# Two of the 31 convolution taps moved to TensorE as matmuls with diagonal weights that begin the PSUM sum of the odd taps

**Profiler page.** One profiled execution on the slowest core, in us unless ns is written; L12 is line 12 of the kernel. 1 busy time (PEld: TensorE's weight loads), 2 busy tenths in 40 slices (PEclk: granted clock), 3 DMA queues, 4 the chain that ended last, 5 costly groups with the idle time before them and its releaser, 6 DMA issues.

```text
span 2816.5 us, 32188 instructions
## 1 busy us (share of the span) xinstructions
PE 2600.8 (92%) x12212; PEld 2045.9 (73%) x12212; DVE 1243.6 (44%) x1689; ACT 869.6 (31%) x1274; POOL 871.2 (31%) x437
## 2 busy tenths in 40 slices
PE   7999669999989989899699999999899999999996
PEld 5877357767667767677577767788688888888884
DVE  6999763454444344433454455455432121121123
ACT  5555432234434334334233233222322010010111
POOL 2988542222211212211122211122233232323232
PEclk9999889999989999989789999999999999999998
DMA  3111201111111101101111111132011111111111
GB/s 118 46 47 46 78 23 66 47 44 35 28 35 28 36 27 35 36 26 30 26 49 47 50 43 38 32 92 60 30 45 49 49 46 52 45 52 45 52 45 67
DMA packets 104540, 130.02 MB, mean 46 GB/s; under 512 B 71544, under 2 KB 74616, under 8 KB 104440
## 3 DMA queue, kind: packets, MB, share of 16 engines
q1 hardware_dynamic: 30096, 107.27, 11.9%
q10 hardware_dynamic: 74344, 21.29, 3.9%
HBM read 117.85 MB, written 4.39 MB: 43 GB/s over the span
## 4 chain that ended last, share of the span: by engine, by line
PE 75%; DVE 10%; issue 5%; ACT 4%; DMA 2%; ACTq 2%; POOL 1%; DVEq 0%; SPq 0%; POOLq 0%
PE ps_A L490 32%; PE ps_B L490 27%; PE ps_C L729 2%; PE ps_B L564 2%; PE ps_C L587 2%; PE ps_D L587 2%; PE ps_A L676 1%; PE ps_C L692 1%; POOL ta L425 1%; DMA kT<-k_in 1%; PE ps_C L510 1%; PE ps_D L692 1%; DMA stats_dram<-st 1%; PE ps_D L510 1%; PE ps_B L676 1%
## 5 line engine op out<-in xcount | busy, mean ns | idle before, releaser
L407 POOL CAST w_hi<-w_raw 128x1024 fp32r<-128x1024 f32 x162 | 174.0, 1074 | 1771.2 <-issue 904.6
L400 POOL TENSOR_TENSOR w_lo<-w_raw,w_hi 128x1024 fp32r<-128x1024 f32 x188 | 483.3, 2571 | 61.1 <-ACT w_hi L974 48.1
L490 PE MATMUL ps_A<-HA_hi,w_hi 128*128 128x512 f32 x960 | 312.9, 407 | 47.6 <-POOL HA_lo L449 23.4
L490 PE MATMUL ps_A<-HA_lo,w_hi 128*128 128x512 f32 x960 | 300.3, 394 | 0.0
L490 PE MATMUL ps_A<-HA_hi,w_lo 128*128 128x512 f32 x960 | 299.9, 394 | 0.0
L490 PE MATMUL ps_B<-HA_hi,w_hi 128*128 128x512 f32 x832 | 274.9, 412 | 6.2 <-DVE G L1477 3.3
L490 PE MATMUL ps_B<-HA_lo,w_hi 128*128 128x512 f32 x832 | 261.1, 395 | 0.0
L490 PE MATMUL ps_B<-HA_hi,w_lo 128*128 128x512 f32 x832 | 259.6, 394 | 0.0
L490 PEld LDWEIGHTS ps_A<-HA_hi,w_hi 128*128 128x128 f32 x960 | 178.4, 190 | 98.0 <-issue 46.6
L490 PEld LDWEIGHTS ps_A<-HA_hi,w_lo 128*128 128x128 f32 x960 | 182.7, 190 | 39.4
L490 PEld LDWEIGHTS ps_A<-HA_lo,w_hi 128*128 128x128 f32 x960 | 182.7, 190 | 39.3
(11 more groups left out here) (318 smaller groups left out, 4002.5 us busy)
## 6 DMA issues: line engine op xcount, KB each, us to landing
w_raw<-w_dram SPq DMA_DIRECT2D x188, 512.0 KB, 3.6
X<-x_dram SPq DMA_DIRECT2D x8, 512.0 KB, 8.7
X<-x_dram ACTq DMA_DIRECT2D x8, 512.0 KB, 7.3
out_dram<-X SPq DMA_DIRECT2D x8, 512.0 KB, 2.8
wp_sb<-wp_dram ACTq DMA_DIRECT2D x16, 128.0 KB, 2.1
qT<-q_in ACTq DMA_DIRECT2D x48, 32.0 KB
kT<-k_in ACTq DMA_DIRECT2D x48, 32.0 KB
p_A<-p_dram ACTq DMA_DIRECT2D x2, 512.0 KB, 4.0
```

Of the source, the lines that this page charges most:

```text
L400: pool.tensor_tensor(w_lo[q][:, :, :], w_raw[q][:, :, :], w_hi[q][:, :, :].bitcast(F32), ALU.subtract).then_inc(S[f"w_ready{q}"], 1)
L407: pool.tensor_copy(w_hi[q][:, :, :], w_raw[q][:, :, :]).then_inc(S["w_rounded"], 1)
L490: op = pe.matmul(AB[b][:, cols], wt[:, w0 + k, :], act[:, k, cols], start=(first and k == ks[0] and step == 0), stop=(last and k == ks[-1] ...
```

**Timings so far.**

- time, median of 3 runs: 2819.52 us (2817.83 to 2820.96)
- profiled execution: 2818.27 us, span 2816.5 us
- granted TensorE clock, mean over the span: 0.961
- busy: TensorE matmul / weight load: 2600.8 us (92%) / 2045.9 us (73%)
- busy: VectorE / ScalarE / GpSimd: 1243.6 us (44%) / 869.6 us (31%) / 871.2 us (31%)

**Computes.**

```python
def conformer_conv_branch(h, w_in, dw, dw_b, ln_g, ln_b, w_out):
    u = h @ w_in
    a, b, gate = jnp.split(u, [CONV_DIM, 2 * CONV_DIM], axis=-1)
    y = a * jax.nn.sigmoid(b)
    y = lax.conv_general_dilated(
        y, dw[:, None, :].astype(y.dtype), window_strides=(1,),
        padding=((CONV_WIDTH - 1, 0),), dimension_numbers=('NWC', 'WIO', 'NWC'),
        feature_group_count=CONV_DIM) + dw_b
    y = layer_norm(y, ln_g, ln_b)
    y = jax.nn.silu(y) * jax.nn.silu(gate)
    return y @ w_out
```

**Patch.** Taps 1 and 3 are no longer done by VectorE. For each channel tile ScalarE scales the identity matrix by the two columns of weights (two 128x128 activations into `tap_diag`), and TensorE multiplies these with the shifted input: two taps in two halves are four plain fp32 matmuls into ps_D, placed after a(c) and before b(c) of the next channel tile (for the last tile, after the last gate). VectorE adds its other odd taps (5 to 19) onto that sum; it has 19 taps instead of 21, in a new order that does the even taps 0 to 10 first. Neighbours in that order with the same accumulator now wait for each other; before, even and odd taps alternated throughout.

```diff
@@ TensorE
+            def first_taps(u):
+                pe.wait_ge(S["tap_diag_ready"], n.next("tap_diag_ready"))
+                pe.wait_ge(S["glu_ready"], n.next("glu_ready"))
+                pe.wait_ge(S["odd_free"], n.now("odd_free"))
+                n.next("odd_free")
+                for c in range(2):
+                    for i, j in enumerate(PE_TAPS):
+                        op = pe.matmul(CD[1][:, c * HALF:(c + 1) * HALF], tap_diag[i][:, :],
+                                       ypad[u][:, j + c * HALF:j + (c + 1) * HALF], start=(i == 0),
+                                       stop=(i == len(PE_TAPS) - 1))
+                op.then_inc(S["odd_begun"], 1)
+
             pe.wait_ge(S["ones_loaded"], 16)
             opening(0, HA)
-            for t in range(1, 5):
+            for t in range(1, 3):
                 linear(t % 2, HA)
-            with n.loop(pe, KT // 2 - 1, w_ready0=3, w_ready1=3, ab_free0=3, ab_free1=3):
+            first_taps(0)
+            for t in range(3, 5):
+                linear(t % 2, HA)
+            with n.loop(pe, KT // 2 - 1, w_ready0=3, w_ready1=3, ab_free0=3, ab_free1=3, tap_diag_ready=2, glu_ready=2,
+                        odd_free=2):
                 for t in range(6):
                     linear((t + 1) % 2, HA)
+                    if t % 3 == 0:
+                        first_taps((t // 3 + 1) % 2)
             linear(1, HA)
+            first_taps(1)
@@ ScalarE, tap_products, part 0
                     act.wait_ge(S["act_dw_ready"], n.next("act_dw_ready"))
+                    act.wait_ge(S["odd_begun"], n.now("odd_begun"))
+                    n.next("odd_begun")
+                    for i, j in enumerate(PE_TAPS):
+                        op = act.activation(tap_diag[i][:, :], ident[:, :], ACT.Identity, scale=act_dw[:, j:j + 1])
+                    op.then_inc(S["tap_diag_ready"], 1)
@@ VectorE
-            ENDS = (0, TAPS // 3, 2 * TAPS // 3, TAPS)
+            ORDER = (0, 2, 4, 6, 8, 10, 5, 12, 7, 14, 9, 16, 11, 18, 13, 15, 17, 19, 20)
+            DONE = len(ORDER)
+            ENDS = (0, 6, 13, DONE)
             def taps(u, c, part):
-                for j in range(ENDS[part], ENDS[part + 1]):
+                for at in range(ENDS[part], ENDS[part + 1]):
+                    j = ORDER[at]
                     tap, win = dw_col(c, j), ypad[u][:, j:j + T]
                     acc = CD[j % 2][:, :]
-                    dve.wait_ge(S["dve_tap"], n.now("dve_tap", 1))
+                    if j == PE_TAPS[-1] + 2:
+                        dve.wait_ge(S["odd_begun"], n.next("odd_begun"))
+                    same = at > 0 and (ORDER[at - 1] - j) % 2 == 0
+                    dve.wait_ge(S["dve_tap"], n.now("dve_tap", 0 if same else 1))
...
-                    elif j == 1:
-                        op = dve.tensor_scalar(acc, win, tap, None, ALU.mult)
...
                 if part == 2:
                     dve.wait_ge(S["dve_tap"], n.now("dve_tap"))
-                    dve.tensor_tensor(Y[:, c, :], Y[:, c, :], CD[TAPS % 2][:, :], ALU.add).then_inc(S["dve_tap"], 1)
-                    dve.wait_ge(S["dve_tap"], n.next("dve_tap"))
+                    dve.tensor_tensor(Y[:, c, :], Y[:, c, :], CD[1][:, :], ALU.add).then_inc(S["odd_free"], 1)
+                    dve.wait_ge(S["odd_free"], n.next("odd_free"))
```

More of the change, by code:

```diff
@@ L69 @@
 POOL_TAPS = 10
+PE_TAPS = (1, 3)
 NORMS = 7
@@ L102 @@
 NK = 3 * P
-RAISED = {"ab_free0": "pe", "ab_free1": "pe", "w_ready0": "sp", "w_ready1": "sp", "u_ready": "act",
+RAISED = {"odd_free": "dve", "ab_free0": "pe", "ab_free1": "pe", "w_ready0": "sp", "w_ready1": "sp", "u_ready": "act",
           "y_ready": "pool"}
@@ L201, in build @@
         wp_sb = [rt.take(f"wp_sb{i}", [P, PLE_K, P]) for i in range(2)]
+        tap_diag = [rt.take(f"tap_diag{i}", [P, P]) for i in range(len(PE_TAPS))]
         def col(name, k=0, n=1):
@@ L1034, in _ @@
             act.wait_ge(S["dw_loaded"], 16)
+            act.wait_ge(S["ident_loaded"], 16)
             round_weights(0)
@@ L1039, in _ @@
             with n.loop(act, KT // 2 - 1, ab_free0=3, ab_free1=3, w_loaded0=48, w_loaded1=48, lin_done0=3,
-                        lin_done1=3, glu_ready=2, act_dw_ready=2, pool_tap=2 * (POOL_TAPS - 1),
+                        lin_done1=3, glu_ready=2, act_dw_ready=2, odd_begun=2, pool_tap=2 * (POOL_TAPS - 1),
                         tap_product=2 * POOL_TAPS) as i:
@@ L1481, in _ @@
             TAPS = CONV_W - POOL_TAPS
-            ENDS = (0, TAPS // 3, 2 * TAPS // 3, TAPS)
+            ORDER = (0, 2, 4, 6, 8, 10, 5, 12, 7, 14, 9, 16, 11, 18, 13, 15, 17, 19, 20)
+            DONE = len(ORDER)
+            ENDS = (0, 6, 13, DONE)
             def taps(u, c, part):
-                for j in range(ENDS[part], ENDS[part + 1]):
+                for at in range(ENDS[part], ENDS[part + 1]):
+                    j = ORDER[at]
                     tap, win = dw_col(c, j), ypad[u][:, j:j + T]
                     acc = CD[j % 2][:, :]
-                    dve.wait_ge(S["dve_tap"], n.now("dve_tap", 1))
+                    if j == PE_TAPS[-1] + 2:
+                        dve.wait_ge(S["odd_begun"], n.next("odd_begun"))
+                    same = at > 0 and (ORDER[at - 1] - j) % 2 == 0
+                    dve.wait_ge(S["dve_tap"], n.now("dve_tap", 0 if same else 1))
                     if j == 0:
                         op = dve.tensor_scalar(acc, win, tap, dcol("dw_b", c), ALU.mult, ALU.add)
-                    elif j == 1:
-                        op = dve.tensor_scalar(acc, win, tap, None, ALU.mult)
                     else:
-                        out = Y[:, c, :] if j == TAPS - 1 else acc
+                        out = Y[:, c, :] if at == DONE - 1 else acc
                         op = dve.scalar_tensor_tensor(out, win, tap, acc, ALU.mult, ALU.add)
@@ L1537, in conv_pass @@
                 evacuate(G[:, c - 1, :], u ^ 1)
-            dve.memset(CD[1][:, 0:1], 0.0).then_inc(S["dve_tap"], 1)
+            dve.memset(eps[:, :], EPS).then_inc(S["dve_tap"], 1)
             n.next("dve_tap")
+            dve.sem_inc(S["odd_free"], 1)
             gated_values(0, 0)
@@ L1544, in _ @@
             with n.loop(dve, KT // 2 - 1, ab_free0=3, ab_free1=3, lin_done0=3, lin_done1=3, sig_ready=2, glu_ready=2,
-                        dve_tap=2 * (TAPS + 1), pool_tap=2 * (POOL_TAPS - 1), y_ready=2,
+                        dve_tap=2 * DONE, odd_begun=2, odd_free=2, pool_tap=2 * (POOL_TAPS - 1), y_ready=2,
                         tap_product=2 * POOL_TAPS) as i:
```

**Effect.** Change in run time: +1.8%.

The changed kernel takes 2871.54 us (median of 5 runs, 2866.77 to 2874.18) against 2819.52 us: 1.0184 times the kernel before, 95% interval 1.017 to 1.0198. The profiled execution took 2874.18 us, its span 2872.4 us. That is slower, as forecast, by 1.8% and clear of the noise, but beyond the forecast range.

A forecast was written before the change was run, and what follows sets the result against it. TensorE was to take over the pace from VectorE, with a pass of 39.5 us: 4.5 x 7 = 32 us over about seven passes, plus a few in the first, 35 us in all, giving 2854 us, between 2841 and 2866.

The forecast's parts named there:

- VectorE set the pace by 2.4 us, and TensorE would take over: Convolution stage, per pass: VectorE 35.0 us against TensorE's 32.6 us before; after the change TensorE sets the pace.
- The relief of VectorE is partly given back to dependent taps: VectorE's taps: two fewer save 2.4 us; eight neighbours sharing an accumulator wait for the 1.28 us to end, returning some.
- TensorE waits for the diagonals, since their maker first waits for the same projection tile: TensorE before the tap matmuls: stands still about 2.3 us for ScalarE's rounding, weight copy, two small activations and handovers.
- 39.5 us for a pass: TensorE's pass: 32.6 + 3.4 + 2.3 = 38.3 us at least, plus ScalarE's products and gate delaying 1 to 2 us.
- Four plain fp32 matmuls take 3.44 us: TensorE's added work per pass: two such matmuls (four records) took 1.72 us, so four take 3.44 us.
- the forecast of 34.5 us: Whole kernel's slowdown: 4.5 x 7 = 32 us plus a few in the first passes, put at 35 us in all.
- the loss of the first passes: First passes of the stage, which ran at TensorE's own 32.6 us: they lose a few us more, beyond the 32 us.
- The end of the stage hardly changes: End of the stage, where GpSimd's sums are awaited: claimed to hardly change; no size given.
- The strongest case against a slowdown, diagonals ready early: Diagonals ready for TensorE: pass 36.0 us, shorter tail, near 2819 us, not slower; chances of faster 0.03, same 0.04.

**Why the prediction had the direction right and the size wrong.**

**The main cause.** The kernel became 52 us slower because the tap matmuls went onto TensorE, which had 2.4 us to spare in a pass of this stage where they need 3.44 us; and because their weights come late, which stops TensorE for 4 us a pass and lowers its clock for the matmuls behind the stop, so that they take 6.04 us. Three kernels give the parts by the start of the second output-projection tile (the mark, from one profiled execution each), which the change moved by 55.7 us:

| step | mark, us | difference |
|---|---|---|
| before | 391.98 | |
| VectorE's 19 taps alone, no tap matmuls | 387.95 | -4.0 |
| with tap matmuls, diagonals a pass ahead | 406.34 | +18.4 |
| the change | 447.65 | +41.3 |

The last step agrees with the trace of the change. In the seven blocks that lie on the path TensorE waited 2.03 + 3.93 + 3.99 + 4.01 + 3.98 + 4.01 + 4.00 = 26.0 us, and their matmuls took 39.9 us instead of 7 x 3.60 = 25.2 us, which is 14.7 us for the clock; together 40.7 us. The eighth block stands ahead of sums that wait for GpSimd anyway.

**VectorE set the pace by 2.4 us, and TensorE would take over: right, though TensorE does not do it alone.** Before, in the later passes, VectorE was busy for 34.25 of 35.0 us of a pass and TensorE for 32.85 us:

```profile
150.00:185.00 35.00, 32.85 (x145) 26.59 (x144) 34.25 (x26) 18.73 (x18) 28.69 (x13) 1.00 0.15 45
```

With the diagonals ready in time TensorE alone sets the pace: it works through the five passes from 118.7 to 299.2 us without a gap, and VectorE has time to spare (165.91 of 180.50 us busy):

```profile
118.70:299.20 180.50, 180.50 (x761) 142.63 (x761) 165.91 (x126) 98.17 (x106) 147.60 (x61) 1.00 0.14 44
```

In the changed kernel TensorE shares the path: of the 42.1 us from one block of tap matmuls to the next (142.00 to 184.10 us) 14.9 us lie on ScalarE and GpSimd, which finish the diagonals.

**The relief of VectorE is partly given back to dependent taps: right.** The two taps save 2.4 us, and eight neighbours on the same accumulator, which start 1.44 instead of 1.19 us apart, give 2.0 us of it back. With VectorE's part alone the kernel took 2817.58 us against 2819.24 us, a ratio of 0.9996 (0.9986 to 1.0006).

**TensorE waits for the diagonals, since their maker first waits for the same projection tile: right, and nearly the right size.** The prediction had 2.3 us and 1 to 2 us more for the gate and the products ahead of it, and took 39.5 us for a pass, which is about 3.5 us of wait. Measured were 4.0 us. Both parts of the forecast are in it, but in the changed kernel the tile held the rounding back in the first block alone (a wait of 2.03 us). Later the gate and the products ahead of it held it back 2 us longer, so 4.0 us. With the gate moved behind the diagonals the rounding waited for the tile again, and the stop was 2.0 us.

**Four plain fp32 matmuls take 3.44 us: the step that failed.** That figure came from matmuls at the full clock. Behind the wait the same matmuls took 5.40 to 6.74 us, 6.04 us on average over the second to the seventh block, at a granted clock of 0.54 to 0.68. The prediction counted the idle time and left out that idle time lowers the clock of the work that follows. That the clock did it, and not the operands, is shown twice: with the diagonals ready, all eight blocks took 3.60 us at a clock of 1.00, and with the wait filled by matmuls whose result is thrown away they took 3.60 to 3.71 us, and the stage was 12.95 us shorter by the mark, although TensorE did twice the extra work. The Trainium skill, "TensorE: Matmul & The Clock Gate", section "What's actually happening", says that "the default state is throttled, and activity releases the throttle"; the filled wait agrees, at 3.71 us against 5.40 us. Its section "HAM oscillation — how this bites in real kernels" tells of a loop in which each tile's operand comes late by DMA, so that every tile starts slow. Here ScalarE makes the late operand, and the same was seen: seven of eight blocks ran slow, one in each pass of 42.4 us.

**How much each term was off.** A pass took 42.4 us instead of 39.5 us: 2.6 us more for the matmuls (6.04 against 3.44) and some 0.5 us for the wait (their sum is 0.2 us too high because a block overlaps the next tile). By the mark the forecast of 34.5 us was short by 21.2 us. Over the seven blocks on the path the matmuls took 39.9 us instead of 24.1 us, 15.9 us more, and the waits 26.0 us instead of 24.5 us, 1.5 us more. A second term was too small as well: the loss of the first passes, for which the forecast allowed 3 us. Before the change TensorE first waits for VectorE at 155.32 - 1.19 = 154.1 us, so three of the seven passes ran at 32.6 us; each of them lost 2.4 us more than the others, 7.2 us in all, 4.2 us more than allowed. These come to 21.6 us, less 1.2 us at the end of the stage; the other 0.8 us is left open. The median moved by 52.0 us, so there the forecast was short by 17.5 us. The first such wait in the timeline before:

```profile
155.32 0.70 PE L490 MATMUL ps_A<-HA_hi,w_hi 128*128 128x512 f32 x2 [1.19 <-DVE G L1477]
```

**The end of the stage hardly changes: right.** From the end of the last projection tile to the mark it took 98.05 us before (293.93 to 391.98 us) and 96.84 us after (350.81 to 447.65 us).

**The strongest case against a slowdown, diagonals ready early, would not have held either.** It was put at 2819 us, with a pass of 36.0 us and a shorter end of the stage; that kernel ran, and took 2834.19 us. Its pass was 36.1 us, but TensorE without a gap at 36.1 us is still slower than VectorE at 35.0 us, and the first passes, which ran at 32.6 us before, lost 3.44 us each. The last projection tile ended 15.5 us later than before (309.44 against 293.93 us), and the end of the stage gave only 1.2 us back. Within these passes the four matmuls do not fit, whenever their weights come, since they need 3.44 us where TensorE had 2.4 us; a place for them outside these passes was not tried.

**What to carry to other kernels.**

Before moving work to another engine, compare its spare time in one pass of that stage with what the work costs there, here 2.4 us against 3.44 us; the share of busy time does not tell it. When a matmul waits for an operand that another engine makes late, price the matmuls behind the wait at the lower clock as well, and make the operand a pass ahead. When taking steps out of an alternating chain, look at which neighbours now depend on each other: here they gave back 2.0 of 2.4 us.

**What the runs showed of the hardware that was not expected.**

A stop of TensorE as short as 2.0 us can be followed by the lower clock: with the gate behind the diagonals every wait was 1.98 to 2.04 us, and three of eight blocks then took 5.40 us, five 3.70 us. What decides between the two cases was not settled. Work whose result nobody uses made the stage shorter: four matmuls, 3.59 us together, in each wait moved the stage's end 12.95 us forward in the profiled execution (the median time fell by 6.7 us), because the four behind them ran at full clock.
